# A chunked delta-rule recurrence with two inversion levels instead of three and each scan step in halves

**Trace summary.** One profiled execution on the slowest core, in us unless ns is written; L12 is line 12 of the kernel. 1 busy time (PEld: TensorE's weight loads), 2 busy tenths in 40 slices (PEclk: granted clock), 3 DMA queues, 4 the chain that ended last, 5 costly groups with the idle time before them and its releaser, 6 DMA issues. The chain is left out here.

```text
span 909.7 us, 21088 instructions; the slowest of 8 cores (903.2 to 909.7 us)
## 1 busy us (share of the span) xinstructions
PE 813.6 (89%) x8742; PEld 732.5 (81%) x8742; DVE 548.4 (60%) x1085; ACT 393.9 (43%) x752; POOL 195.8 (22%) x402
## 2 busy tenths in 40 slices
PE   6899988999769996898988897989897999999995
PEld 5799987998726555687777776889896999999994
DVE  5833475667865405877854543547786866666444
ACT  5422443534524134566543333546444644444341
POOL 4411122122440241544444524000001100000001
PEclk9999997999959998999999899899998899999998
DMA  6413423342230112222121111335454466665641
GB/s 166 138 58 112 153 80 112 101 149 94 71 108 1 38 20 55 66 65 64 25 57 34 35 37 58 117 118 166 158 183 142 137 187 183 183 180 168 199 157 46
DMA packets 58394, 95.96 MB, mean 105 GB/s; under 512 B 27542, under 2 KB 34422, under 8 KB 58172
## 3 DMA queue, kind: packets, MB, share of 16 engines
q1 hardware_dynamic: 57916, 93.56, 34.2%
q0 software_dynamic: 384, 1.07, 0.5%
HBM read 81.35 MB, written 12.47 MB: 103 GB/s over the span
## 5 line engine op out<-in xcount | busy, mean ns | idle before, releaser
L87 PE MATMUL pr_u_ps<-pr_h_hi,pr_whi 128*128 128x258 f32 x456 | 135.7, 298 | 5.4 <-DVE pr_wlo L1233 3.5
L87 PE MATMUL fi_b<-en_h_hi,en_whi 128*128 128x256 f32 x448 | 129.5, 289 | 6.5 <-DVE en_h_lo L2681 5.5
L87 PE MATMUL pr_u_ps<-pr_h_hi,pr_wlo 128*128 128x258 f32 x456 | 130.6, 286 | 0.0
L87 PE MATMUL pr_u_ps<-pr_h_lo,pr_whi 128*128 128x258 f32 x456 | 130.6, 286 | 0.0
L197 DVE TENSOR_TENSOR en_wlo<-spare,en_whi 128x1024 fp32r<-128x1024 f32 (+1 forms) x100 | 119.2, 1197 | 16.9 <-ACT en_whi L192 13.7
L87 PE MATMUL fi_b<-en_h_hi,en_wlo 128*128 128x256 f32 x448 | 127.9, 285 | 0.0
L87 PE MATMUL fi_b<-en_h_lo,en_whi 128*128 128x256 f32 x448 | 127.8, 285 | 0.0
L192 ACT ACTIVATE en_whi<-spare 128x1024 fp32r<-128x1024 f32 (+1 forms) x100 | 102.8, 1031 | 23.7 <-PE fi_b L87 23.0
L87 PEld LDWEIGHTS pr_u_ps<-pr_h_hi,pr_whi 128*128 128x128 f32 x456 | 88.5, 194 | 8.1 <-DVE pr_wlo L1233 4.0
L87 PEld LDWEIGHTS fi_b<-en_h_hi,en_whi 128*128 128x128 f32 x448 | 86.9, 194 | 7.7 <-issue 6.9
L87 PEld LDWEIGHTS pr_u_ps<-pr_h_hi,pr_wlo 128*128 128x128 f32 x456 | 88.4, 194 | 0.7 <-issue 0.5
(11 more groups left out here) (349 smaller groups left out, 1887.2 us busy)
## 6 DMA issues: line engine op xcount, KB each, us to landing
spare<-w_rest SPq DMA_DIRECT2D x92, 512.0 KB, 3.7
pr_w<-w_in SPq DMA_DIRECT2D x21, 512.0 KB, 4.9
uT<-branches SPq DMA_DIRECT2D x9, 512.0 KB, 2.9
pp_work<-xT SPq DMA_DIRECT2D x16, 258.0 KB, 4.1
blocks_a<-rf_abk SPq DMA_DIRECT2D x12, 256.0 KB, 2.3
spare<-w_rest SPq DMA_DIRECT2D x8, 384.0 KB, 3.7
blocks_a<-rw_abk SPq DMA_DIRECT2D x8, 256.0 KB, 2.3
rf_abk<-uT SPq DMA_DIRECT2D x13, 128.0 KB, 2.5
```

What stands on the lines that cost most here:

```text
L87: mm = pe.matmul(out, w[a](k), x[b](k), start=start and k == 0 and part == 0, stop=stop and k == kt - 1 and part == 2)
```

**Timings so far.**

| | before |
| --- | --- |
| median of 3 runs | 917.62 us (915.76 to 921.83) |
| the profiled execution's own time | 911.46 us |
| its span | 909.7 us |
| PE busy | 813.6 us (89%) |
| DVE busy | 548.4 us (60%) |
| ACT busy | 393.9 us (43%) |
| POOL busy | 195.8 us (22%) |

**Computes.**

```python
def centred_shift_mix(p, mu):
    prev = jnp.pad(p[:, :-1], ((0, 0), (1, 0), (0, 0)))
    nxt = jnp.pad(p[:, 1:], ((0, 0), (0, 1), (0, 0)))
    return p + (0.5 * (prev + nxt) - p) * mu

def rwkv7_scan(r, decay, k, v, a_vec, b_vec, reverse):
    b, n, h, d = r.shape

    def step(S, inp):
        r_t, w_t, k_t, v_t, a_t, b_t = inp
        sa = jnp.einsum('bhvk,bhk->bhv', S, a_t)
        S = S * w_t[:, :, None, :] + sa[..., None] * b_t[:, :, None, :] + v_t[..., None] * k_t[:, :, None, :]
        return S, jnp.einsum('bhvk,bhk->bhv', S, r_t)

    xs = tuple(jnp.swapaxes(t, 0, 1) for t in (r, decay, k, v, a_vec, b_vec))
    s0 = jnp.zeros((b, h, d, d), jnp.float32)
    _, ys = lax.scan(step, s0, xs, reverse=reverse)
    return jnp.swapaxes(ys, 0, 1)

def rwkv7_bidirectional(z, w0, w_up, a0, a_up, g_up, k_k, k_a, r_k, lnx_w, lnx_b):
    ...
    w_log = -jax.nn.softplus(-(w0.astype(f32) + jnp.einsum('btdr,drc->btdc', jnp.tanh(wd), w_up.astype(f32)))) - 0.5
    decay = jnp.exp(-jnp.exp(w_log))
    kk = hs(k * k_k.astype(f32))
    kk = kk / jnp.maximum(jnp.sqrt(jnp.sum(kk * kk, axis=-1, keepdims=True)), 1e-12)
    k_dir = k[:, :, None, :] * (1.0 + (a - 1.0) * k_a.astype(f32))
    y = jnp.zeros((b, n, RWKV_HEADS, RWKV_HEAD), f32)
    for d, rev in enumerate((False, True)):
        y = y + rwkv7_scan(hs(r), hs(decay[:, :, d]), hs(k_dir[:, :, d]), hs(v), -kk, kk * hs(a[:, :, d]), rev)
    y = ((y - mu) * lax.rsqrt(var + LNX_EPS)).reshape(b, n, RWKV_WIDTH) * lnx_w.astype(f32) + lnx_b.astype(f32)
    ...
    return (y + bonus.reshape(b, n, RWKV_WIDTH)) * g

def encoder_layer(x, ln_mix_pre, ln_mix_post, ln_ffn_pre, ln_ffn_post, w_in, q_gain, k_gain, shift_mu,
                  w0, w_up, a0, a_up, g_up, k_k, k_a, r_k, lnx_w, lnx_b, w_branch, w_out, w_ffn_in, w_ffn_out):
    dt = x.dtype
    b, n = x.shape[:2]
    h = rms_norm(x, ln_mix_pre)
    u = h @ w_in
    attn = axial_gqa_attention(u[..., OFF_Q:OFF_K], u[..., OFF_K:OFF_V], u[..., OFF_V:OFF_R], q_gain, k_gain)
    z = centred_shift_mix(u[..., OFF_R:OFF_GATE].astype(jnp.float32), shift_mu.astype(jnp.float32))
    rw = rwkv7_bidirectional(z, w0, w_up, a0, a_up, g_up, k_k, k_a, r_k, lnx_w, lnx_b).astype(dt)
    gates = jax.nn.sigmoid(u[..., OFF_GATE:IN_COLS].astype(jnp.float32)).reshape(b, n, N_BRANCH, D_MODEL)
    br = jnp.stack([attn.astype(dt), rw], axis=2)
    br = jnp.einsum('btjc,jcd->btjd', br, w_branch).astype(jnp.float32)
    merged = jnp.sum(gates * br, axis=2).astype(dt)
    x = x + rms_norm(merged @ w_out, ln_mix_post)
    h = rms_norm(x, ln_ffn_pre)
    gu = h @ w_ffn_in
    f = (jax.nn.silu(gu[..., :D_FF]) * gu[..., D_FF:]) @ w_ffn_out
    return x + rms_norm(f, ln_ffn_post)
```

**Change tried.** The third level is gone. `Zd` now holds the two diagonal 64 x 64 inverses and the scan solves in halves: `p`, then `u` for the first half of the chunk, `c` (the second half's right-hand side less what the first half contributes), then `v`, the solution of the second half. A pair has ten places: six parts of levels and the four turns of the next pair, with a scan step in each. GpSimd makes the first part of the solve of pair m + 2 in the eighth place of pair m, ahead of the masks of pair m + 1, and the other two parts in pair m + 1. The four fronts' products lie in the first four places. SyncE's gathers and sends have places of their own. There are eight slots for fronts instead of seven, five tiles `Zd` and `bk` instead of four, two `X` instead of four, and no tile `Z`. The early gate products are cut into quarters, and the tiles of the end lie elsewhere.

```diff
--- before.py
+++ after.py
...
@@ -1709,7 +1710,7 @@
 
     hs_s, id_s = const.hs, const.id
     causal_s, same_s, eye_s = first.causal, first.same, first.eye
-    SL, SZ = AHEAD + 3, 4
+    SL, SZ = AHEAD + 4, 5
     slots = [first.slots[:, i * 16 * P:(i + 1) * 16 * P] for i in range(FIRST_SLOTS)]
     abk = lambda r: slots[r % SL][:, 0:(16 if own(r) else 8) * P].rearrange("p (m d n) -> p m d n", m=2, d=2)
     ab = lambda r, d, i: abk(r)[:, 0, d, head(i)]
...
@@ -1745,23 +1746,22 @@
...
-    pe_scan = Steps(sem("pe_scan"), same([f"{m}_{d}" for m in ("p", "u", "ys") for d in D2]))
...
+    pe_scan = Steps(sem("pe_scan"), same([f"{m}_{d}" for m in ("p", "u", "c", "v", "ys") for d in D2]))
...
@@ -1770,46 +1770,52 @@
...
-    PARTS = [(n, part) for n in range(LEVELS) for part in (("T", "X", "Z") if n < END else ("T", "end"))]
-
-    SCANS = [[(0, 0)], [(0, 1)], [(0, 2), (0, 3)], [(0, 4), (0, 5)], [(1, 0)], [(1, 1)], [(1, 2), (1, 3)], [(1, 4), (1, 5)]]
-    FRONTS = [[(0, 0), (0, 1)], [(0, 2), (0, 3), (0, 4)], [], [(1, 0), (1, 1)], [(1, 2), (1, 3), (1, 4)], [], [], []]
-
-    def walk(front, solve, turn, level, scan, prepare, prepared, end=lambda place: None):
+    PARTS = [(n, part) for n in range(END) for part in ("T", "X", "Z")]
+
+    OPENED = 7
+    TURNS = [(0, "bk"), (1, "bk"), (0, "X"), (1, "X")]
+    PLACES = len(PARTS) + len(TURNS)
+
+    SCANS = [[(0, 0)], [(0, 1)], [(0, 2)], [(0, 3)], [(0, 4), (0, 5)], [(1, 0)], [(1, 1)], [(1, 2)], [(1, 3)], [(1, 4), (1, 5)]]
+    FRONTS = [[(0, 0), (0, 1)], [(0, 2), (0, 3), (0, 4)], [(1, 0), (1, 1)], [(1, 2), (1, 3), (1, 4)], [], [], [], [], [], []]
+
+    def walk(front, solve, turn, level, scan, prepare, prepared, end=lambda place: None, at_place=lambda m, i: None):
 
         def beside(m, place):
-            if m < PAIRS:
+            if m < PAIRS and place < 2 * OWN_PLACES:
                 prepare(m, place)
 
-        for r in range(2):
-            for what in ("bk", "X"):
-                turn(r, what)
+        for rr, what in TURNS:
+            turn(rr, what)
         for m in range(NM):
             if m == PAIRS:
                 prepared()
-            for i, (n, part) in enumerate(PARTS):
-                level(m, n, part)
+            for i in range(PLACES):
+                if i < len(PARTS):
+                    level(m, *PARTS[i])
+                elif m + 1 < NM:
+                    rr, what = TURNS[i - len(PARTS)]
+                    turn(2 * m + 2 + rr, what)
+                at_place(m, i)
                 beside(m, 2 * i)
                 if m:
                     for rr, step in SCANS[i]:
                         scan(2 * m - 2 + rr, step)
-                if m + 1 < NM and i < len(STEPS):
-                    solve(m + 1, i)
+                if 0 < m < NM - 1 and i + 1 < len(STEPS):
+                    solve(m + 1, i + 1)
+                if i == OPENED and m + 2 < NM:
+                    solve(m + 2, 0)
                 for rr, step in FRONTS[i]:
                     if 2 * m + AHEAD + rr < NR:
                         front(2 * m + AHEAD + rr, step)
                 beside(m, 2 * i + 1)
                 if m == NM - 1:
                     end(("level", i))
-            for r in (2 * m + 2, 2 * m + 3):
-                for what in ("bk", "X"):
-                    if r < NR:
-                        turn(r, what)
...
@@ -2029,27 +2029,29 @@
...
                         send_front(sp, r)
-                        if r % 2 == 0:
-                            gather_blocks(sp, r)
-
-                def level(m, n, part):
-                    if (n, part) == PARTS[5] and m + 1 < NM:
-                        gather_solution(sp, m + 1)
+
+                def at_place(m, i):
+                    if i == 2 and 2 * m + AHEAD < NR:
+                        gather_blocks(sp, 2 * m + AHEAD)
+                    if i == 3 and m + 1 < NM:
+                        send_solution(sp, m + 1)
+                    if i == 5 and m + 1 < NM:
                         if 2 * m + AHEAD + 1 < NR:
                             gather_blocks(sp, 2 * m + AHEAD + 1)
-                    if (n, part) == PARTS[6] and m == FETCH_AT // 2 + 1:
+                        gather_solution(sp, m + 1)
+                    if i == 6 and m == FETCH_AT // 2 + 1:
 
                         sp.wait_ge(pe_scan.sem, pe_scan.whole(PP * SLOTS_PRE))
                         sp.wait_ge(z_in, 4 * 16 * (m + 2))
                         fetch_end(sp, fetched)
                         sp.dma_start(rstd, const.rstd_own).then_inc(fetched, 16)
-                    if (n, part) == PARTS[6] and m == FETCH_AT // 2 + 2:
+                    if i == 6 and m == FETCH_AT // 2 + 2:
                         sp.wait_ge(z_in, 4 * 16 * (m + 2))
                         for j in range(RING):
...
@@ -2083,7 +2085,7 @@
                         invert(r)
                         pool.wait_ge(z_in, 4 * 16 * (r // 2 + 1))
                         if r >= SZ:
-                            pool.wait_ge(pe_level.sem, pe_level.value((r - SZ) // 2, f"X{END - 1}_11"))
+                            pool.wait_ge(pe_scan.sem, pe_scan.value(r - SZ, "v_1"))
...
@@ -2119,47 +2112,36 @@
...
                 def level(m, n, part):
                     if part == "Z":
                         for i in R2:
                             r = 2 * m + i
-                            if n == END - 1 and r >= SZ:
-                                act.wait_ge(pe_scan.sem, pe_scan.value(r - SZ, "u_1"))
                             for d in D2:
                                 act.wait_ge(pe_level.sem, pe_level.value(m, f"Z{n}_{i}{d}"))
-                                turned = INV[i][d][:, 2 * P:3 * P]
-                                if n == END - 1:
-                                    for q in map(half, R2):
-                                        ins = act.activation(heads(Z[r % SZ][q, d, :])[:, :, q],
-                                                             turned[q, :].rearrange("p (h n) -> p h n", h=2), ACT.Copy)
-                                else:
-                                    ins = act.activation(Zd[r % SZ][:, d, :], turned, ACT.Copy)
-                                act_level.done(ins, m, f"Z{n}_{i}{d}")
+                                act_level.done(act.activation(Zd[r % SZ][:, d, :], INV[i][d][:, 2 * P:3 * P], ACT.Copy),
+                                               m, f"Z{n}_{i}{d}")
 
                 def scan(r, n):
-                    if not own(r) and n == 0:
-                        act.wait_ge(pe_scan.sem, pe_scan.value(r, "p_1"))
-                        act_scan.done(act.activation(p_both[:, :], SN[0][:, 0:2 * P], ACT.Copy), r, "p")
-                    if not own(r) and n == 1:
-                        act.wait_ge(pe_scan.sem, pe_scan.value(r, "u_1"))
-                        act_scan.done(act.activation(u_both[:, :], SN[0][:, 2 * P:4 * P], ACT.Copy), r, "u")
+
+                    if not own(r) and n < 4:
+                        q, name = half(n // 2), "pucv"[n]
+                        tile, cols = (p_both, slice(0, 2 * P)) if n % 2 == 0 else (u_both, slice(2 * P, 4 * P))
+                        act.wait_ge(pe_scan.sem, pe_scan.value(r, f"{name}_1"))
+                        act_scan.done(act.activation(tile[q, :], SN[0][q, cols], ACT.Copy), r, name)
                     for d in D2:
-                        if own(r) and n == 0:
-                            act.wait_ge(pe_scan.sem, pe_scan.value(r, f"p_{d}"))
-                            act_scan.done(act.activation(p_s[d], SN[d][:, 0:P], ACT.Copy), r, f"p_{d}")
-                        if own(r) and n == 1:
-                            act.wait_ge(pe_scan.sem, pe_scan.value(r, f"u_{d}"))
-                            act_scan.done(act.activation(u_s[d], SN[d][:, P:2 * P], ACT.Copy), r, f"u_{d}")
+                        if own(r) and n < 4:
+                            q, name = quarters(r, d)[n // 2], "pucv"[n]
+                            tile, cols = (p_s[d], slice(0, P)) if n % 2 == 0 else (u_s[d], slice(P, 2 * P))
+                            act.wait_ge(pe_scan.sem, pe_scan.value(r, f"{name}_{d}"))
+                            act_scan.done(act.activation(tile[q, :], SN[d][q, cols], ACT.Copy), r, f"{name}_{d}")
...
@@ -2210,13 +2188,8 @@
                                                m, f"T{n}_{i}{d}")
                             if part == "X":
                                 dve.wait_ge(pe_level.sem, pe_level.value(m, f"X{n}_{i}{d}"))
-                                xs = X[r % SZ][:, d, :]
+                                xs = X[r % 2][:, d, :]
                                 dve_level.done(dve.tensor_tensor(xs, bank[:, P:2 * P], xs, ALU.add), m, f"X{n}_{i}{d}")
-                            if part == "end":
-                                dve.wait_ge(pe_level.sem, pe_level.value(m, f"Z{n}_{i}{d}"))
-                                dve_level.done(dve.tensor_copy(
-                                    heads(Z[r % SZ][first, d, :])[:, :, second],
```

(126 more changed lines are left out.)

63 lines of the change are left out of this document (19 added, 44 removed).

**Outcome.** Change in run time: +4.7%.

| | before | changed |
| --- | --- | --- |
| median | 917.21 us (915.76 to 921.83, 4 runs) | 960.61 us (958.06 to 962.3, 4 runs) |
| ratio to before | | 1.0467 (1.0432 to 1.0502) |
| span of the profiled execution, slowest core | 909.7 us | 958.5 us |
| mean TensorE clock of the cores | 0.945 to 0.954 | 0.923 to 0.935 |
| TensorE busy, slowest core | 813.6 us (89%) | 825.9 us (86%) |

The time is 43 us longer, and all of it lies in the recurrence. On core 5 the first mask of the recurrence starts at 342.4 us before and 343.0 after, and the first product behind the recurrence starts at 612.1 and 655.8.

What follows compares the result with a forecast made beforehand. TensorE was taken as near its limit in the recurrence, late pairs as paced by a GpSimd loop. Plus 8 to 16, minus 6, minus 3 and minus 8 were summed to about minus 3: 915 us, range 899 to 930.

Steps and rivals of the forecast that it cites:

- the four late pairs: Late recurrence pairs with own fronts: each 2 to 4 us longer, plus 8 to 16 us, with more half clock after waits.
- the four pairs with the preparation: Recurrence pairs with the preparation: each 1 to 3 us shorter, minus 8 us for the four.
- the pair without fronts: The recurrence pair that has no fronts: forecast 6 us shorter.
- the end: The last pair of the recurrence: forecast 3 us shorter.
- The loop: Late pairs, mask through levels, last front, blocks and solve's first third to next mask: 26 to 28 us.
- Half clock: TensorE in the late pairs' loop: long waits hold it at half clock, four pairs take 29 to 30 us, time 930 us.
- The split of the scan: Scan on TensorE: four small products added a round, estimated at 0.6 us a pair from neighbouring product rows.
- the removed level: Third level leaves TensorE, saving 2.4 us a pair; net of the split 1.8 us on each of ten pairs, 18 us.

**Why the prediction was wrong.**

The prediction said 915 us, within 1% of before, from 899 to 930. The kernel took 960.61, 4.7% more than before. On core 5 the terms came out so: the four late pairs, forecast at plus 8 to 16 us, gave plus 30.4; the four pairs with the preparation, forecast at minus 8, gave plus 15.7; the pair without fronts and the end, forecast at minus 6 and minus 3, gave minus 3.0 together. The largest miss is that of the pairs with the preparation.

**The main cause is the place of the first third of the solve ahead of the mask.** GpSimd runs its program in order. The third of the solve of pair m + 2 needs blocks of fronts that TensorE makes in pair m, and stood before the mask of pair m + 1, which TensorE needs to begin pair m + 1. That closed a loop that ran once a pair. Shown from both sides: the third put ahead of the mask in the kernel before, and nothing else, made 973.84 us of 917 (ratio 1.0615, 1.0560 to 1.0670); put behind the masks again in the changed kernel alone, it gave back 28 of 43 us (932.55 us); and with the gather of the solution no longer issued behind the last blocks as well, the time was that of before (916.79 us, ratio 0.9975). The changed order of those two transfers without the move of the third made 971.75 us, so the third is first and the transfers' order a second way through the same fronts.

Where each acts shows in the eight cores' times from mask to mask (lowest to highest core, us):

| kernel | four pairs with the preparation | four pairs with own fronts |
| --- | --- | --- |
| before | 101.0 to 106.1 | 96.4 to 101.2 |
| before, with the third ahead of the mask | 126.1 to 130.3 | 124.6 to 129.5 |
| changed | 116.1 to 118.8 | 124.6 to 129.7 |
| changed, the third behind the masks | 101.0 to 103.8 | 111.2 to 117.0 |
| the same, and the solution gathered ahead of the last blocks | 96.0 to 97.9 | 102.5 to 106.6 |
| the same, and the solution's transfers earlier still | 94.0 to 95.5 | 96.4 to 103.8 |

The scan steps of one round can fall on either side of a mask, so differences of some 3 us between rows are not to be read. In the pairs with the preparation the third alone accounts for the loss. In those with own fronts, going by the middle of the eight cores, putting it back gave 14 us of the 29, the solution's gather ahead of the blocks another 10, and its still earlier transfers 6.

The Trainium skill, in "PSUM — Partial Sum Buffer", section "Engine vs sequencer instructions", calls the queue of GpSimdE strict FIFO. By that rule a mask whose data are there still waits; this case's traces agree: with the solution's gather issued by 549.9 us, and such gathers landing 1.8 us after their issue, its mask started at 560.69, behind the third and an addition of 2.34 us.

**The loop was named, and its length was mis-sized.** I put 26 to 28 us from mask to mask for a late pair. One such pair took 32.2 us (494.81 to 526.99), in these parts, with my figure behind each:

| part | measured | mine |
| --- | --- | --- |
| mask to the start of the levels (turns and last scan step, at half clock) | 5.1 us | 3 to 5 |
| levels to the last front's products | 12.9 us | 11 |
| its mask by VectorE | 1.3 us | 1.4 |
| its end to the end of the block gathers' issue | 6.6 us | 4.7 |
| to the third's start | 1.4 us | 1.3 |
| the third, to the mask's start | 4.9 us | 4.6 |

Two parts were short. The levels' places held waits and slow products that I had not counted: a wait of 1.42 us for the states at 502.68 stood in the first place. And I had taken the send and gathers from the old queue, where nothing stood ahead of the send; in the new order the gather of the other front and the sends of the solution (511.40 to 514.92) did, and the issue of the four gathers took 3.25 us instead of 1.9. The four late pairs cost 30.4 us, where I had put 8 to 16. Two slips of arithmetic made the forecast milder still: against the 22.8 us that I had read for a pair before, 26 to 28 is 3 to 5 us longer and not 2 to 4, and the middles of my terms add up to minus 5, not minus 3.

**The pairs with the preparation had the wrong sign.** I gave each 1 to 3 us less, since TensorE was the limit there and lost products. They took 15.7 us more in sum. The same loop runs through them: before each third GpSimd waited about 6 us for the blocks (total, times, longest, core 5), and the third came ahead of the mask.

```profile
POOL rf_Zb L1916 <- DMA rf_UL<-blocks_a: 25.4, 4, 6.6
```

I had worked the loop out for the late pairs and applied a budget of products to the early ones. With the third behind the masks and the solution gathered earlier, these four pairs took 96.0 to 97.9 us on the eight cores against 101.0 to 106.1 before: about 6 us less, part of which is only the scan of one round that falls behind the last of these masks (on core 5 five rounds' scans instead of six). It was the loop that turned the sign.

**Half clock was put on the slow side and belonged in the middle.** With longer waits TensorE lost speed as well: in the recurrence the granted clock fell from 0.95 to 0.89, which is to say more time at 1.2 instead of 2.4 GHz, and the turn behind a wait of 7.9 us took 1.12 us against 0.68 at full clock. 156 fewer instructions took 6.7 us longer (241.2 us against 234.5); the idle time grew by 37 us, 28.7 of it the wait for the mask. Not every wait was followed by half clock. On core 5 of the changed kernel the five turns behind waits of 3.9 to 9.8 us all took 1.12 us; of the three behind waits of 2.1 to 2.8 us one took 1.12, the others 0.68 and 0.74. The kernel before has a full-speed turn behind a wait for the mask one pair ahead of the slow one that I had read:

```profile
469.41 0.68 PE L2316 MATMUL rw_FR<-co_id,rw_Zd 64*64 64x64 f32 x16 [2.31 <-POOL rw_Zd L2089]
```

The Trainium skill, in "Advanced Engine Details and Errata", section "Clock Domains", says that the array's clock is gated to 1.2 GHz when it idles. The rows behind the long waits agree; behind the short ones they show both speeds.

**The split of the scan was put at a quarter of its price.** I had put 24 us on the removed level over ten pairs and 6 on the four small products that the split adds to a round, which left 18 if TensorE set the pace. On core 5 the level's products (`rw_X` and `rw_Z` into `rw_INV`) were busy for 23.0 us. The product with the inverse took 13.7 us in the kernel before; with the solve and both of the solution's transfers put right, its three steps (`rw_p` with `rw_Zd` twice, and `rw_u` with `rf_abk` or `rw_abk` between them) took 36.3 (busy time by group; groups overlap a little). So the split added 22.6 us, and next to nothing was left. First the kernel before, then the other (line, engine, operation, tiles, shapes, count, busy us, mean ns, idle before):

```profile
L2399 PE MATMUL rw_SN<-rw_p,rw_Z 128*64 128x64 f32 x320 | 13.7, 228 | 0.0
L2361 PE MATMUL rw_INV<-rw_Z,rw_T 64*64 64x64 f32 x160 | 10.2, 224 | 0.5 <-DVE rw_T L2202 0.5
L2340 PE MATMUL rw_INV<-rw_X,rf_abk 64*64 64x64 f32 x96 | 8.0, 226 | 0.7
L2340 PE MATMUL rw_INV<-rw_X,rw_abk 64*64 64x64 f32 x64 | 4.8, 226 | 0.4
```

```profile
L2372 PE MATMUL rw_SN<-rw_p,rw_Zd 64*64 64x64 f32 x160 | 12.8, 229 | 1.4 <-ACT rw_p L2137 1.0 <-ACT rw_p L2143 0.4
L2359 PE MATMUL rw_SN<-rw_p,rw_Zd 64*64 64x64 f32 x160 | 11.6, 223 | 0.5 <-ACT rw_p L2143 0.5
L2366 PE MATMUL rw_SN<-rw_u,rf_abk 64*64 64x64 f32 x96 | 7.3, 226 | 0.0
L2366 PE MATMUL rw_SN<-rw_u,rw_abk 64*64 64x64 f32 x64 | 4.6, 227 | 0.0
```

Each of the three groups of 8 took 0.63 to 0.68 us, nearly as long as the single group of 16 (0.69 us) that they replaced; why was not isolated. With the loop open and the solution's transfers early the ratio to before was 0.9963 (0.9908 to 1.0019). In that run TensorE also waited 8.5 us for the states between scan steps on core 5, where the kernel before waited 4.7 us.

**The end of the recurrence gained a third of what I had put.** I had forecast minus 6 us for the pair without fronts and minus 3 for the end. From mask to mask the pair became 6.7 us shorter on core 5, which looks like a hit, and the end 3.7 us longer; but some of TensorE's work had only moved behind the mask, and together they gained 3.0 us. The third alone, moved in the kernel before, gave 2.7 there, so this gain is the third's and not the removed level's.

**What to carry to other kernels.**

When work is moved ahead in an engine's program to fill a wait, list what each moved piece waits for, and follow that back: if it leads to something that comes after the instruction now behind it, in the same round, the move closes a loop, and the loop's length, not the filled wait, sets the pace. Add up that loop for every kind of round, early ones too, with the queue of transfers in its new order. A pair in which the moved work is absent is a free control in the trace. And take the price of added small products from rows of groups of their own size, not from the price of one product in a large group: here 8 cost what 16 did.

**What the runs showed of the hardware.**

The issue of four block gathers of 8 KB took 1.36 to 3.38 us in the recurrence, over all cores and runs, with a median of 1.74. In the pair on core 1 told above it took 2.58 and 3.25 us. There the gather of the solution, next in the queue, was issued at 520.79, right behind the 3.25 us that ended at 520.70. In the same pair a front sent to DRAM at 514.96 was read back from 517.45, 2.5 us later; in the recurrence over all cores and runs the shortest such distance was 2.0 us.
